# Head 0's gates cut into short parts between weight splits, and each head's convolution placed one wide tile earlier

## What was changed

In head 0 VectorE's gate work moves and is cut. The first multiplication by the norm goes from K_'s third quarter to its second, with ScalarE's log-sigmoid one quarter earlier too and the taking of MK from the fourth to the third. The former `gate_scans` becomes three parts at MV's quarters 0 to 2: `gates_in_order` ahead of that quarter's split (with `constants`), `forget_scan` behind it, and `running_max` a quarter on; `gates_in_place` goes from MV's last quarter to the first of V_, ahead of its split. The convolution of head h is taken out of the stages that follow V_'s second quarter (for head 0 those stand in MK of head 1): it is cut into the key side and the own-query side, which stand at quarters 1 and 2 of MV of that head (of V_ for head 0). The `mixer` of the head before moves from V_'s third quarter to its second. A semaphore `conv_clear` stands in for `work_ready` ahead of the first convolution.

```diff
--- before.py
+++ after.py
@@ -421,7 +421,7 @@
         wide_taken, direct_done = sem("wide_taken"), sem("direct_done")
         own_copied, own_turned, own_taken = sem("own_copied"), sem("own_turned"), sem("own_taken")
 
-        consts_ready, work_ready = sem("consts_ready"), sem("work_ready")
+        consts_ready, conv_clear, work_ready = sem("consts_ready"), sem("conv_clear"), sem("work_ready")
         x_hi_ready, x_lo_ready, x_sq, x_sum = sem("x_hi_ready"), sem("x_lo_ready"), sem("x_sq"), sem("x_sum")
         own_scaled, own_hi, own_lo, own_sq, own_sum = sem("own_scaled"), sem("own_hi"), sem("own_lo"), sem("own_sq"), sem("own_sum")
         norm_done, rstd_ready = sem("norm_done"), sem("rstd_ready")
@@ -555,7 +555,8 @@
             pool.dma_start(mask[:], masks).then_inc(mask_loaded, 16)
             link(nc.gpsimd.memset(mk_u[:, 0:PAD], 0.0))
             link(nc.gpsimd.memset(own_e[:], 1.0))
-            link(nc.gpsimd.memset(mq_c[:], 0.0))
+            nc.gpsimd.memset(mq_c[:], 0.0).then_inc(conv_clear, 1)
+            pool.wait_ge(conv_clear, 1)
 
             pool.wait_ge(mine_ready, 1)
             for r in range(3):
@@ -1209,7 +1210,7 @@
                         first_stages(h, q)
                 elif (n, q) == (K_, 1):
                     norms()
-                elif (n, q) == (K_, 3):
+                elif (n, q) == (K_, 2):
                     log_sigmoid()
                 elif (n, q) == (MV, 0):
                     own_norm()
@@ -1425,7 +1426,6 @@
                 link(nc.vector.tensor_tensor(gz[:], gate_raw, rstd[0:GATE_W, :], ALU.mult))
                 nc.vector.tensor_scalar(gb[:], gz[GATE_F:GATE_W, :], sm[GATE_F:GATE_W, S_BG:S_BG + 1], None, ALU.add
                                         ).then_inc(gz_ready, 1)
-                link(nc.vector.tensor_scalar(gz[0:HEADS, :], gz[0:HEADS, :], sm[0:HEADS, S_BG:S_BG + 1], None, ALU.add))
 
             def exchange(a):
 
@@ -1439,18 +1439,22 @@
                                                          op0=ALU.mult, op1=ALU.add)
                 link(ins)
 
-            def gate_scans():
-
+            def gates_in_order():
                 dve.wait_ge(gl_ready, 1)
-                dve.wait_ge(g4_clear, 1)
+                link(nc.vector.tensor_scalar(gz[0:HEADS, :], gz[0:HEADS, :], sm[0:HEADS, S_BG:S_BG + 1], None, ALU.add))
                 link(nc.vector.scalar_tensor_tensor(out=gl[:], in0=gb[:], scalar=0.0, in1=gl[:], op0=ALU.min, op1=ALU.subtract))
                 exchange(gl[:])
                 exchange(gz[0:HEADS, :])
+
+            def forget_scan():
+                dve.wait_ge(g4_clear, 1)
                 for s in (slice(0, SEQ), slice(SEQ, SE)):
                     ins = nc.vector.tensor_tensor_scan(out=gb[:, s], data0=gl[:, s], data1=zero_row[:, s], initial=0.0,
                                                        op0=ALU.add, op1=ALU.add)
                 link(ins)
                 link(nc.vector.tensor_tensor(gz[0:HEADS, 0:SE], gz[0:HEADS, 0:SE], gb[:, 0:SE], ALU.subtract))
+
+            def running_max():
                 for s, m0 in ((slice(0, SEQ), 0.0), (slice(SEQ, SE), sm[0:HEADS, S_M0:S_M0 + 1])):
                     ins = nc.vector.tensor_tensor_scan(out=gM[:, s], data0=gz[0:HEADS, s], data1=gz[0:HEADS, s], initial=m0,
                                                        op0=ALU.max, op1=ALU.max)
@@ -1496,24 +1500,26 @@
                         ins = nc.vector.tensor_tensor(two(OUTS[n][:]), wide_bank(u), two(rstd[:]), ALU.mult)
                     ins.then_inc(wide_taken, 1)
 
-            def conv(p):
+            def conv(p, sides=(0, 1)):
 
                 if p == 0:
 
-                    dve.wait_ge(work_ready, 1)
+                    dve.wait_ge(conv_clear, 1)
                 dve.wait_ge(wide_taken, wide_of(p, MK) + 1)
                 dve.wait_ge(own_taken, own_of(p, MQ))
                 mq_u, at = own(p, MQ), S_SH + p * PAD
 
                 sc = S_SC + p * PAD
-                nc.vector.scalar_tensor_tensor(out=mk_u[:, CS:CS + PAD], in0=mk_u[:, LEAD:LEAD + PAD], scalar=sm[:, S_A:S_A + 1],
-                                               in1=sm[:, sc:sc + PAD], op0=ALU.mult, op1=ALU.add)
-                if p == 0:
-                    nc.vector.scalar_tensor_tensor(out=mk_u[:, CT:CT + PAD], in0=mk_u[:, LEAD:LEAD + PAD],
-                                                   scalar=sm[:, S_B:S_B + 1], in1=sm[:, S_SC_B:S_SC_B + PAD],
-                                                   op0=ALU.mult, op1=ALU.add)
-                link(nc.vector.tensor_tensor(mq_u[:, IN_SH:IN_S], mq_u[:, IN_SH:IN_S], sm[:, at:at + PAD], ALU.add))
-                for u, out, n_, tile in ((mk_u, mk_T, CS + SLOT if p else CW, HEADS + p), (mq_u, mq_c, N_OWN_IN - PAD, p)):
+                if 0 in sides:
+                    nc.vector.scalar_tensor_tensor(out=mk_u[:, CS:CS + PAD], in0=mk_u[:, LEAD:LEAD + PAD], scalar=sm[:, S_A:S_A + 1],
+                                                   in1=sm[:, sc:sc + PAD], op0=ALU.mult, op1=ALU.add)
+                    if p == 0:
+                        nc.vector.scalar_tensor_tensor(out=mk_u[:, CT:CT + PAD], in0=mk_u[:, LEAD:LEAD + PAD],
+                                                       scalar=sm[:, S_B:S_B + 1], in1=sm[:, S_SC_B:S_SC_B + PAD],
+                                                       op0=ALU.mult, op1=ALU.add)
+                    link(nc.vector.tensor_tensor(mq_u[:, IN_SH:IN_S], mq_u[:, IN_SH:IN_S], sm[:, at:at + PAD], ALU.add))
+                both = ((mk_u, mk_T, CS + SLOT if p else CW, HEADS + p), (mq_u, mq_c, N_OWN_IN - PAD, p))
+                for u, out, n_, tile in (both[side] for side in sides):
                     for j in range(CONV_W):
                         w = sm[:, S_CW + tile * CONV_W + j:S_CW + tile * CONV_W + j + 1]
                         if j == 0:
@@ -1524,6 +1530,8 @@
                                                                  op0=ALU.mult, op1=ALU.add)
                         if j < CONV_W - 1:
                             link(ins)
+                if 1 not in sides:
+                    return
                 nc.vector.tensor_copy(conv_sb[:, HEADS + p, 0, :], mk_u[:, CS + SLOT:CS + SLOT + PAD])
                 nc.vector.tensor_copy(conv_sb[:, HEADS + p, 1, :], mk_u[:, CS + DEC:CS + DEC + PAD])
                 nc.vector.tensor_copy(conv_sb[:, p, 0, :], mq_u[:, IN_SH - PAD:IN_SH])
@@ -1643,14 +1651,15 @@
                     mlstm_weights(p)
                 elif (n, q) == outputs_at(p):
                     normalise(p)
-                elif (n, q) == (V_, 2):
-                    mixer(p)
+                if n == MV and q in (1, 2):
+                    conv(p + 1, (q - 1,))
 
             def first_stages(h, q):
 
                 if q == 1:
                     squares_low(h)
-                    conv(h)
+                    if h:
+                        mixer(h - 1)
                 elif q == 2:
                     denominators(h)
                 elif q == 3:
@@ -1670,8 +1679,13 @@
                 ins.then_inc(own_taken, 1)
 
 
-            TAKE, TAKE_AT = {K_: MK, MV: K_, V_: MV}, {(0, K_): 3, (0, MV): 2}
+            TAKE, TAKE_AT = {K_: MK, MV: K_, V_: MV}, {(0, K_): 2, (0, MV): 2}
             for s, (t, q) in enumerate(ORDER):
+                if t and (*STREAM[t], q) == (0, MV, 0):
+                    constants()
+                    gates_in_order()
+                elif t and (*STREAM[t], q) == (0, V_, 0):
+                    gates_in_place()
                 if s + 4 >= AT_START:
                     split(s + 4)
                 if t == 0 or len(STREAM[t]) == 3:
@@ -1683,16 +1697,14 @@
                     own_out(LEAVES[h, n])
                 if h:
                     stage(h - 1, n, q)
-                elif (n, q) == (K_, 2):
+                elif (n, q) == (K_, 1):
                     gates()
                 elif (n, q) == (MV, 0):
-                    constants()
+                    forget_scan()
                 elif (n, q) == (MV, 1):
-                    gate_scans()
+                    running_max()
                 elif (n, q) == (MV, 2):
                     lambdas()
-                elif (n, q) == (MV, 3):
-                    gates_in_place()
 
                 if n in TAKE and q == TAKE_AT.get((h, n), 0):
                     evacuate(h, TAKE[n])
@@ -1700,6 +1712,8 @@
                     evacuate(h, V_)
                 if h and n == V_ and (h, q) != (HEADS - 1, 3):
                     first_stages(h, q)
+                elif (h, n) == (0, V_) and q in (1, 2):
+                    conv(0, (q - 1,))
 
             def scores_taken(c):
                 if c < 3:
```

## The computation

```python
xn = rms_norm(x, p['norm1_w'])
aq, ak, av, mq, mk, mv, mo, mi, mf = split_in(xn @ p['w_in'])
...
qk_c[...] = causal_conv(concat(mq, mk), conv_buf, conv_w, conv_b)   # 4 taps, then SiLU
ig = gates[..., :8];  lf = log_sigmoid(gates[..., 8:])              # gates = (mi, mf) + b_gates
b = cumsum(lf);  m_t = max(b + m, running max of (b - b_s + ig_s))
d = exp(log_d - m_t);  num, den, h = ...                            # chunkwise recurrence
ml = rms_norm(h, ml_norm_w) * sigmoid(mo)
...
x = x + concat(att, ml) @ w_out
x = x + square(relu(rms_norm(x, norm2_w) @ w_up)) @ w_down
```

## Where the time went without the edit

| what | us |
| --- | --- |
| median of 3 runs | 994.93 (994.45 to 996.53) |
| the profiled execution, its own time | 993.2 |
| its span, slowest core (core 2) | 991.4 (cores: 985.3 to 991.4) |
| TensorE busy | 955.5 (96%) |
| VectorE busy | 699.5 (71%) |
| ScalarE busy | 575.6 (58%) |

### Profiler output for the unedited kernel

The page is one execution under the profiler, slowest core; times in us unless marked ns, Lnnn a source line. Parts: engine busy times, 40 slices in busy tenths (PEclk is TensorE's granted clock), DMA queues, the critical chain, the costliest instruction groups (busy, mean ns, idle before and its releaser), DMA issues. The chain is left out here.

```text
span 991.4 us, 12209 instructions; the slowest of 8 cores (985.3 to 991.4 us)
## 1 busy us (share of the span) xinstructions
PE 955.5 (96%) x4577; PEld 728.0 (73%) x4577; DVE 699.5 (71%) x1070; ACT 575.6 (58%) x875; POOL 21.7 (2%) x54
## 2 busy tenths in 40 slices
PE   6998999999999999999999999999999999999997
PEld 5986878877777788888887666676677676666665
DVE  6977565756657555555457558899888888888776
ACT  6665553544635434243525557787777776666664
POOL 1010200000000000000000000000000000000000
PEclk9998999999999999999999999999999999999999
DMA  8776663475555333505249999999999999999994
GB/s 272 249 227 162 186 141 107 87 225 136 159 149 137 96 84 88 167 21 157 65 153 333 287 311 340 346 345 332 341 341 337 337 339 343 338 345 340 343 338 143
DMA packets 58523, 229.22 MB, mean 231 GB/s; under 512 B 6992, under 2 KB 7632, under 8 KB 39040
## 3 DMA queue, kind: packets, MB, share of 16 engines
q1 hardware_dynamic: 56928, 224.55, 70.1%
q0 software_dynamic: 1248, 3.67, 2.8%
q10 hardware_dynamic: 288, 0.22, 0.1%
HBM read 227.05 MB, written 1.37 MB: 230 GB/s over the span
## 5 line engine op out<-in xcount | busy, mean ns | idle before, releaser
L630 PE MATMUL psum<-x_parts,w_hi 128*128 128x512 f32 x896 | 280.0, 394 | 0.0
L1357 DVE TENSOR_TENSOR w_lo<-raw_a,w_hi 128x512 fp32r<-128x512 f32 (+1 forms) x228 | 152.6, 683 | 157.6 <-ACT w_hi L1006 157.3
L1006 ACT ACTIVATE w_hi<-raw_a 128x512 fp32r<-128x512 f32 (+1 forms) x228 | 139.0, 622 | 186.6 <-PE psum L630 143.0
L630 PEld LDWEIGHTS psum<-x_parts,w_hi 128*128 128x128 f32 x896 | 165.8, 188 | 32.9
L630 PE MATMUL psum<-x_parts,w_lo 128*128 128x512 f32 x448 | 175.0, 391 | 0.0
L630 PEld LDWEIGHTS psum<-x_parts,w_lo 128*128 128x128 f32 x448 | 84.1, 188 | 18.3
L1730 DVE TENSOR_TENSOR w_lo<-raw_x,w_hi 128x1024 fp32r<-128x1024 f32 x48 | 57.0, 1221 | 17.8 <-ACT w_hi L1265 17.0
L867 PE MATMUL psum<-b_first,mix_hi 128*96 128x512 f32 x212 | 66.3, 394 | 0.0
L1730 DVE TENSOR_TENSOR b_first<-raw_x,b_first 128x1024 fp32r<-128x1024 f32 x48 | 58.5, 1219 | 0.7
L1730 DVE TENSOR_TENSOR b_first<-raw_a,b_first 128x1024 fp32r<-128x1024 f32 x46 | 56.1, 1220 | 1.2
L867 PE MATMUL psum<-b_first,hid_hi 128*96 128x512 f32 x172 | 54.8, 400 | 0.9 <-DVE b_first L1813 0.9
(11 more groups left out here) (347 smaller groups left out, 1794.3 us busy)
## 6 DMA issues: line engine op xcount, KB each, us to landing
raw_x<-in_mlp SPq DMA_DIRECT2D x62, 1024.0 KB, 24.7
raw_a<-in_proj SPq DMA_DIRECT2D x224, 256.0 KB, 4.6
raw_a<-in_mlp SPq DMA_DIRECT2D x43, 1024.0 KB, 24.8
raw_x<-in_core SPq DMA_DIRECT2D x12, 1024.0 KB, 11.7
raw_m<-in_mlp SPq DMA_DIRECT2D x11, 1024.0 KB, 24.4
raw_g<-in_mlp SPq DMA_DIRECT2D x11, 1024.0 KB, 25.8
raw_a<-in_core SPq DMA_DIRECT2D x8, 1024.0 KB, 7.4
x_stage<-in_x SPq DMA_DIRECT2D x7, 576.0 KB, 10.5
```

Source lines behind the costliest of these rows:

```text
L630: last = nc.tensor.matmul(one_bank(u), stationary, x[:, k, 0:SEQ], start=start, stop=stop)
L1006: nc.scalar.activation(w_hi[:, s % 4, 0:n_], raw_quarter(s)[:, 0:n_], ACT.Copy).then_inc(hi_ready, 1)
L1357: nc.vector.tensor_tensor(w_lo[:, s % 4, 0:n_], raw_quarter(s)[:, 0:n_], w_hi[:, s % 4, 0:n_].bitcast(f32), ALU.subtract).then_inc(lo_read ...
```

## Timing with the edit

Run time went down by 1.5%.

The changed kernel took 980.21 us (median of 4 runs, 979.88 to 982.47) against 995.55 us for the kernel before, measured beside it: a ratio of 0.9851, with a 95% interval of 0.9832 to 0.9870. That is about 15 us less, and outside the range of the prediction on its lower side. Two runs, one with the gates alone in parts and one with the mixer put back, took 1057 and 1067 us with one die at a mean granted clock of 0.85 to 0.92, and are left out of all times and ratios here.

The account below looks back on a forecast made before the run. TensorE was taken to bound the projections. Savings of 4.8 (low parts), 3.0 (clock) and 1.5 us (convolution) made 9.3, less some 0.3 for new small waits 9.0, off 994.9: 986.0 us, between 982.0 and 991.0.

Parts of the forecast that it names:

- 7.8 us for the gates: Head 0's gate scans, cut into parts between splits: 4.8 us of waiting on low parts and 3.0 of clock fall saved.
- the second term: Head 0's earlier convolution shortens the chain through the exponentials to the keys: 1.5 us saved of waits of 1.8 and 0.8.
- 4.8 of the 5.5 us of waiting on low parts: Own quarters, nearly all in head 0: TensorE's waits on low parts of the weights shrink by 4.8 us.
- the fall of the granted clock: Right behind TensorE's idling in head 0: three slow stretches cost 3.4 us, of which 3.0 were counted as saved.
- new small waits: Allowance for waits the change might add, place not named: some 0.3 us taken off the 9.3 us saved.
- only moves where VectorE has room: Later heads: moving their convolution only shifts where VectorE has room; no saving was counted.
- the end moves with the projections: End of the projections: it lets the MLP's loads start, so what is saved there moves the end by as much.
- The feared loss: Seven heads: the convolution's key side, ahead of the output's normalisation, delays TensorE some 1.7 us each; 998 us, slower at 0.05.

## Review

### Why the prediction was right in direction and too small

The change took about 15 us off 995.5 us, where 9 us were forecast (986 us, range 982 to 991). The 15 us have two causes of about equal size. With the gates cut into parts alone, TensorE reached the last head's scores 7.0 us earlier, and the kernel took 0.9927 of the time before (0.9904 to 0.9950). With the convolution (and the mixer that goes with it) moved alone, and the gates left in one block, it was 7.7 us, a ratio of 0.9909 (0.9888 to 0.9930). The forecast had 7.8 us for the gates and 1.5 for the convolution, and the second term is where it failed.

**The gates: right in the main, slightly too large.** The forecast said that the block of 7.8 us of scans between two splits starves TensorE, that cutting it would give back 4.8 of the 5.5 us of waiting on low parts, and that the fall of the granted clock behind it would go too, 3.0 us. The fall went, and 3.9 us of the waiting. On core 2, TensorE took from 75.93 to 94.62 us for the sixteen own quarters behind head 0's values tile, 18.7 us, and after the change from 74.15 to 86.60, 12.45 us. These are the rows on either side:

```profile
75.93 0.39 PE L648 MATMUL psum<-w_hi,mine_hi 128*96 128x512 f32 x1
...
79.75 0.47 PE L648 MATMUL psum<-w_hi,mine_hi 128*96 128x512 f32 x1 [2.27 <-DVE w_lo L1357]
...
82.42 0.74 PE L648 MATMUL psum<-w_hi,mine_hi 128*96 128x512 f32 x1 [1.73 <-DVE w_lo L1357]
...
94.62 0.68 PE L633 MATMUL psum<-x_parts,w_hi 128*128 128x288 f32 x4
```

```profile
74.15 0.40 PE L649 MATMUL psum<-w_hi,mine_hi 128*96 128x512 f32 x1
...
77.47 0.47 PE L649 MATMUL psum<-w_hi,mine_hi 128*96 128x512 f32 x1 [1.08 <-DVE w_lo L1358]
...
86.60 0.70 PE L634 MATMUL psum<-x_parts,w_hi 128*128 128x288 f32 x4
```

Of the 6.2 us between them, 4.00 - 1.08 = 2.9 are waiting, and the other 3.3 are what the slower matmuls cost while the clock was down (0.74, 0.50 and 0.90 in three stretches of 4 us before, 1.00 in all after). That the fall hangs on the waiting is seen in the two runs with one part of the change each: with the gates still in one block it fell again, to 0.62 and 0.52; with the gates in parts it did not. The Trainium skill, "TensorE: Matmul & The Clock Gate", Part 1, says that the throttled state is the default and that activity releases it. The rows agree: the clock fell behind two waits of 2.27 and 1.73 us and came back once the matmuls ran without a gap. A further 1.05 us of waiting, which the forecast counted with the scans, was another, by ScalarE's rows: before the change it computed the log-sigmoid from 50.98 to 53.1 us between two high parts for the own quarters behind the attention keys' tile, and TensorE waited there at 54.38 us; now it is done by 49.4 us, and no wait is left there.

**The wait that stayed: ScalarE's.** The forecast allowed 0.3 us for new small waits; none came. What is left behind the gates, 1.08 us, is the rest of an old one. Of the two waits behind the block only the first, of 2.27 us, came straight from VectorE's late split. The second, of 1.73 us, came through ScalarE, whose weights of the keys need the running maximum and stand ahead of its next high part; after the change they still do (ScalarE before, then after):

```profile
78.53 0.72 ACT L1067 ACTIVATE g<-gz,nM_end 8x512 f32<-8x512 f32 x1 [4.92 <-DVE gm_end L1461]
...
81.01 2.19 ACT L1006 ACTIVATE w_hi<-raw_a 128x512 fp32r<-128x512 f32 x4
```

```profile
73.58 0.72 ACT L1068 ACTIVATE g<-gz,nM_end 8x512 f32<-8x512 f32 x1 [1.74 <-DVE gm_end L1465]
...
75.38 0.66 ACT L1074 ACTIVATE g<-gm 8x544 f32<-8x544 f32 x1
76.06 2.19 ACT L1007 ACTIVATE w_hi<-raw_a 128x512 fp32r<-128x512 f32 x4
```

ScalarE sat idle for 4.92 us before and 1.74 us after, and then worked for 2.5 us on the weights of the keys, until 76.04 us after the change; only then could it write the high part that the next low part is made from.

**The convolution: the step that failed.** The forecast counted 1.5 us of the 1.8 and 0.8 us that TensorE waited for the norm and for the keys, all of it as head 0's, and said of the later heads that their convolution "only moves where VectorE has room". But the waits of the kernel before had two more entries: 2.2 us in two waits ahead of transposes, with no releaser named ("issue"), and 1.6 us for the keys behind the projections. All four went, and with them 7.7 to 7.9 us. Head 0 gained 2.6 us, where 1.5 were counted, and the later heads, where nothing was counted, 15.0 - 9.7 = 5.3. With the convolutions of heads 1 to 7 put back late and the rest of the change kept, the kernel took 0.9894 of the time before, against 0.9851 for the whole change, and 4.8 of the 15.0 us were lost.

The reason is one chain, and it does not show as a busy VectorE. Before the change, in head 2, VectorE's convolution ran from 242.95 to 247.7 us with its copies, ahead of everything that followed. ScalarE stood idle for 5.52 us until it could start the exponentials on the result (timeline of ScalarE, then of VectorE and TensorE):

```profile
249.19 0.73 ACT L1105 ACTIVATE silu_e<-mk_T 128x448 f32<-128x448 f32 x2 [5.52 <-DVE mix L1614]
```

```profile
254.01 0.76 DVE L1548 SCALAR_TENSOR_TENSOR silu_e<-mk_T,silu_e 128x448 f32<-128x448 f32 x2 [2.50 <-ACT own_e L1115]
...
257.26 0.68 DVE L1494 TENSOR_TENSOR v_T<-psum,rstd 128x512 f32<-128x512 f32 x1
...
258.04 0.30 PE L709 MATMUL psum<-ident,v_T 128*128 128x128 f32 x1 [0.85 <-issue]
```

VectorE then waited 2.50 us for ScalarE's sigmoids, did its products, and only behind them took the values out of PSUM, until 257.94 us; 0.1 us later TensorE began to transpose them, having waited 0.85 us. That the values were the releaser was shown by moving only them: in the kernel before, with the values taken ahead of the products, both waits named "issue" were gone (one run: 996.83 us beside 999.38, a difference that two single runs alone would not settle). VectorE works through its instructions in order in these rows. The Trainium skill, "DVE: scalar operands, raw-bit mode, write accounting and state across instructions", section 5, calls its queue one in-order queue. After the change the same exponentials find their input ready:

```profile
233.19 0.73 ACT L1106 ACTIVATE silu_e<-mk_T 128x448 f32<-128x448 f32 x2 [0.24 <-DVE mix L1622]
```

In head 0 and in the last head the chain starts in the same way, and ends at the norm and the keys: ScalarE stood idle for 6.60 and 4.46 us ahead of the same exponentials, and only behind them finished the norm, at 136.50 and 523.41 us, right before TensorE's transposes at 136.55 and 523.47. After the change it idled there for 1.56 and 1.00 us.

The releaser named in both rows of ScalarE is the mixer, as it came last, but it is not what cost the time: with the mixer back at its old place and the convolution early, TensorE's waits and its gain at every head were those of the whole change (15.0 us; ratio 0.9857, 0.9829 to 0.9884).

The waits that went with the convolution come to 2.2 us in head 0, 0.85 and 1.4 in heads 2 and 3 and 2.0 at the last head, 6.4 us; the timelines gained 2.6, 1.0, 1.6 and 2.3. The 0.1 to 0.4 us more at each are not shown as waiting by any row, and stay unexplained.

**That the end moves with the projections: right.** The last head's scores came 15.0 us earlier on the mean of the cores, and the time fell by 15.3 us by the medians, 14.8 by the ratio.

**The feared loss: did not come.** The forecast's strongest way to a slower kernel was that the convolution, now ahead of the output's normalisation, holds up TensorE in seven heads. After the change TensorE waits four times in heads 1 to 6, for 0.17 to 0.49 us, and each of these waits was there before; and the convolution moved alone loses at no head. There was room: in head 2, VectorE had stood idle for 2.61 and 4.31 us ahead of the two splits that now come behind the two sides of the convolution.

### What to carry to other kernels

Price every entry of the bottleneck engine's waits, those without a named releaser too, and follow each back along the engines that work in order: a long piece of work may cost nothing by its own time and still delay, through a second engine, something that it has no data in common with. Look for idle time of the engines in between (here ScalarE's 5.52 us) before calling a move neutral. When work is cut into parts between the steps of a ring, check as well what the other engine of the ring does with the result of the last part.

### What the runs showed of the hardware

A wait of TensorE of 1.08 us in a run of own quarters left the granted clock at 1.00 (the level of 2.4 GHz), while waits of 2.27 and 1.73 us close to one another were followed by three stretches at 0.74, 0.50 (the level of 1.2 GHz) and 0.90; this pair cost about as much again in slower matmuls (3.3 us) as in waiting (4.0 us). The runs do not show where between them the fall begins.
